# Rotated q and k from one projection each, their halves exchanged by a VectorE shuffle, in a hybrid decoder step on eight cores

### What does this kernel compute?

```python
def rope(x, pos):   # rotate-half over the 64 elements of a head
    x1, x2 = xf[..., :half], xf[..., half:]
    return jnp.concatenate([x1 * cos - x2 * sin, x2 * cos + x1 * sin], axis=-1)

# x: (b, l, 1024); every FFN is 1024 -> 2816 -> 1024, twice per layer
x = x + 0.5 * swiglu(rmsnorm(x, g[0]), w_gate, w_up, w_down)
h = rmsnorm(x, g[1])
q, k, v, gate_b, gate_c, hc = jnp.split(h @ mix_w_in, SPLITS, axis=-1)   # 512, 128, 128, 512, 512, 512
q, k = rope(q, pos), rope(k, pos)
att = sliding_window_attention(q, k, v, sink)      # 8 query heads, 2 key heads, window 128
u = gate_c * hc
conv = w[0] * u[t-2] + w[1] * u[t-1] + w[2] * u[t]  # depthwise, 3 taps
x = x + concat(att, gate_b * conv) @ mix_w_out
x = x + 0.5 * swiglu(rmsnorm(x, g[2]), ...)
```

### What was edited?

q and k are projected once. The columns of each head are ordered 0-15, 32-47, 16-31, 48-63, so that an element and its partner lie 16 partitions apart within 32; a stream shuffle on VectorE reads the projection from PSUM and writes its exchanged copy to SBUF, where it is multiplied by sin. The sum of the two products is on GpSimd. The first convolution tap is a ScalarE activation with a scale. Two of four softmax normalisations, on GpSimd, are a multiply by the scalar and a multiply by 1.0 in one instruction. The cos and sin tables, the cached keys and the host's unpacking follow the new order; weight tiles are 18 and not 23.

```diff
@@ -42,6 +42,9 @@
     Grp(0, 0, 1168, 128, 144, 1168, None, (0, 400, 784, 1168), (0, 1, 2)),
     Grp(1, 1168, 1088, 0, 0, 1024, (1024, 1088), (0, 384, 768, 1088), (3, 0, 1)),
 ]
+
+SWAP = [i ^ 16 for i in range(32)]
+HD_ORDER = np.concatenate([np.arange(0, 16), np.arange(32, 48), np.arange(16, 32), np.arange(48, 64)])
 
...
@@ -170,7 +173,7 @@
     xin = din("xin", [128, KC * TCORE])
     wgu = din("wgu", [4, NJ, 128, 2048])
     wd = din("wd", [4, 8, 2, 128, 1408])
-    wmi = din("wmi", [23, 128, 1024])
+    wmi = din("wmi", [18, 128, 1024])
     wmo = din("wmo", [8, 128, 1024])
     wpl = din("wpl", [128, 2048])
...
@@ -715,32 +712,29 @@
                 def drop(*js):
                     wfree(*[W.pop(j) for j in js])
 
-                def rope_unit(j, jp, s, dst, last, f32_out=None):
+                def rope_unit(j, s, dst, last, f32_out=None):
 
                     n, st = s.n, {}
 
                     def one():
-                        get(j, jp)
+                        get(j)
                         st["a"] = pbank()
                         st["r"] = slots()
                         proj(W[j], s.c0, s.c1, st["a"])
-
-                    def two():
-                        st["b"] = pbank()
-                        proj(W[jp], s.c0, s.c1, st["b"])
                         if last:
-                            drop(j, jp)
+                            drop(j)
 
                     def e1():
-                        tt(rp(st["r"][0], slice(0, n)), st["a"](slice(0, n)), cosT(slice(s.c0, s.c1)), ALU.mult)
-
-                    def e2():
                         r0, r1 = st["r"]
-                        tt(rp(r1, slice(0, n)), st["b"](slice(0, n)), sinT(slice(s.c0, s.c1)), ALU.mult)
-                        tt(dst, rp(r0, slice(0, n)), rp(r1, slice(0, n)), ALU.add)
+                        c = slice(0, n)
+                        a_, o_ = st["a"](c), rp(r1, c)
+                        OP("dve", lambda e: e.stream_shuffle(out=o_.ap, in_=a_.ap, mask=SWAP), [a_], [o_])
+                        tt(rp(r0, c), a_, cosT(slice(s.c0, s.c1)), ALU.mult)
+                        tt(o_, o_, sinT(slice(s.c0, s.c1)), ALU.mult)
+                        tt(dst, rp(r0, c), o_, ALU.add, eng="pool")
                         if f32_out is not None:
                             f32_out(r0, r1)
-                    return [one, two], [e1, e2]
+                    return [one], [e1]
 
                 def k_out(s):
@@ -751,11 +745,11 @@
                     return f
 
                 def k_unit(s):
-                    return rope_unit(8, 9, s, kT(slice(128 + s.c0, 128 + s.c1)), s.idx == 2,
+                    return rope_unit(4, s, kT(slice(128 + s.c0, 128 + s.c1)), s.idx == 2,
                                      k_out(s) if g.i == 1 and s.idx == 2 else None)
 
                 def q_unit(j, s):
-                    return rope_unit(j, 4 + j, s, qT(j, slice(s.c0, s.c1)), s.idx == 2)
+                    return rope_unit(j, s, qT(j, slice(s.c0, s.c1)), s.idx == 2)
 
                 if g.i == 0:
...
@@ -843,7 +837,7 @@
                                 u0, u1, u2 = (uT(i, slice(c0 + d, c1 + d)) for d in range(3))
                             else:
                                 u0, u1, u2 = (usx(i, slice(16 * d, 16 * d + 64)) for d in range(3))
-                            ts(cvt, u0, cs(C_CONVW + 0 * 4 + i), None, ALU.mult)
+                            act(cvt, u0, AF.Copy, scale=cs(C_CONVW + 0 * 4 + i))
                             stt(cvt, u1, cs(C_CONVW + 1 * 4 + i), cvt, ALU.mult, ALU.add)
                             stt(cvt, u2, cs(C_CONVW + 2 * 4 + i), cvt, ALU.mult, ALU.add)
 
@@ -992,7 +986,7 @@
                         elif hp == 2:
                             ts(o_, i_, sc_, None, ALU.mult)
                         else:
-                            OP("pool", lambda e, o_=o_, i_=i_, sc_=sc_: e.tensor_scalar(out=o_.ap, in0=i_.ap, scalar1=sc_.ap, scalar2=None, op0=ALU.mult),
+                            OP("pool", lambda e, o_=o_, i_=i_, sc_=sc_: e.tensor_scalar(out=o_.ap, in0=i_.ap, scalar1=sc_.ap, scalar2=1.0, op0=ALU.mult, op1=ALU.mult),
                                [i_, sc_], [o_])
 
                 def trs(i):
...
@@ -1494,15 +1488,12 @@
     def head(h):
         return r(h * 64, h * 64 + 64)
 
-    def headp(h):
-        return np.concatenate([r(h * 64 + 32, h * 64 + 64), r(h * 64, h * 64 + 32)])
+    def roped(h):
+        return h * 64 + HD_ORDER
 
     for hp in range(4):
-        tiles.append(np.concatenate([head(hp), head(hp + 4)]))
-    for hp in range(4):
-        tiles.append(np.concatenate([headp(hp), headp(hp + 4)]))
-    tiles.append(512 + r(128))
-    tiles.append(512 + np.concatenate([headp(0), headp(1)]))
+        tiles.append(np.concatenate([roped(hp), roped(hp + 4)]))
+    tiles.append(512 + np.concatenate([roped(0), roped(1)]))
     tiles.append(640 + r(128))
     for i in range(4):
         tiles.append(1280 + i * 128 + r(128))
@@ -1573,8 +1564,10 @@
     ang = pos.astype(f32)[:, None] * inv[None, :]
     cosv = np.cos(ang).astype(f32).T
     sinv = np.sin(ang).astype(f32).T
-    cosd = np.concatenate([cosv, cosv, cosv, cosv], 0)
-    sind = np.concatenate([-sinv, sinv, -sinv, sinv], 0)
+    quads = [np.concatenate([cosv[a:a + 16], cosv[a:a + 16]], 0) for a in (0, 16)]
+    cosd = np.concatenate(quads + quads, 0)
+    quads = [np.concatenate([-sinv[a:a + 16], sinv[a:a + 16]], 0) for a in (0, 16)]
+    sind = np.concatenate(quads + quads, 0)
     cst = np.zeros((128, NCST), f32)
     gl = [ln_gain[0, 0], ln_gain[0, 1], ln_gain[0, 2], ln_gain[1, 0], ln_gain[1, 1], ln_gain[1, 2], final_gain]
     for gi, gv in enumerate(gl):
```

More of the change, by code:

```diff
@@ L675, in proj @@
                     mm(bk(slice(0, n)), w(k), H(k, c0, c1), k == 0, k == KC - 1)
[L677 to L681, removed]
             def parts(g, s):
@@ L771, in ch @@
                         def ch(cc=cc, st=st):
-                            get(10)
+                            get(5)
                             st["a"] = pbank()
@@ L775, in ch @@
                                 for k in range(KC):
-                                    mm(st["a"](slice(128 * i, 128 * i + 128)), H(k, c, c + 128), W[10](k), k == 0, k == KC - 1)
+                                    mm(st["a"](slice(128 * i, 128 * i + 128)), H(k, c, c + 128), W[5](k), k == 0, k == KC - 1)
                         def ev(vt=vt, cc=cc, st=st):
@@ L793, in ch2 @@
                             for k in range(KC):
-                                mm(st2["a"](slice(0, 128), p=(0, 64)), H(k, S0, S0 + 64), W[10](k), k == 0, k == KC - 1)
+                                mm(st2["a"](slice(0, 128), p=(0, 64)), H(k, S0, S0 + 64), W[5](k), k == 0, k == KC - 1)
                         if s.idx == 2:
-                            drop(10)
+                            drop(5)
                     def ev2():
@@ L815, in c_ @@
                     def c_():
-                        get(11 + i, 15 + i, 19 + i)
+                        get(6 + i, 10 + i, 14 + i)
                         st["c"] = pbank()
                         st["r"] = slots()
-                        proj(W[11 + i], s.c0, s.c1, st["c"])
+                        proj(W[6 + i], s.c0, s.c1, st["c"])
                     def h_():
                         st["h"] = pbank()
-                        proj(W[15 + i], s.c0, s.c1, st["h"])
+                        proj(W[10 + i], s.c0, s.c1, st["h"])
                     def b_():
                         st["b"] = pbank()
-                        proj(W[19 + i], ms.c0, ms.c1, st["b"])
+                        proj(W[14 + i], ms.c0, ms.c1, st["b"])
                         if s.idx == 2:
-                            drop(11 + i, 15 + i, 19 + i)
+                            drop(6 + i, 10 + i, 14 + i)
                     def e1():
@@ L1614, in _core_inputs @@
         xin=ca(_blocks(xin, XBLK)), cosd=ca(cosd), sind=ca(sind), cst=cst, maskd=ca(maskd),
-        ck=ca(ck), cv=ca(cv), ckT=ca(ck.transpose(2, 0, 1)), cvT=ca(cv.transpose(1, 0, 2)),
+        ck=ca(ck), cv=ca(cv), ckT=ca(ck.reshape(16, 128, 2, 64)[..., HD_ORDER].reshape(16, 128, 128).transpose(2, 0, 1)), cvT=ca(cv.transpose(1, 0, 2)),
         sconv=ca(_rows(sc)), spool=ca(_rows(sp)),
@@ L1655 @@
         if half == 1:
-            k_p[0, b] = r["kp"].T.reshape(128, 2, 64)
+            k_p[0, b][..., HD_ORDER] = r["kp"].T.reshape(128, 2, 64)
             v_p[0, b] = r["vp"].reshape(128, 2, 64)
@@ L1661 @@
         v_s[0, sl, 0:124] = r["vs"].reshape(16, 124, 2, 64)
-        k_s[0, sl, 124:128] = r["ksn"].T.reshape(4, 16, 2, 64).transpose(1, 0, 2, 3)
+        k_s[0, sl, 124:128][..., HD_ORDER] = r["ksn"].T.reshape(4, 16, 2, 64).transpose(1, 0, 2, 3)
         v_s[0, sl, 124:128] = r["vsn"].reshape(4, 16, 2, 64).transpose(1, 0, 2, 3)
```

### What does the profiler show before the change?

One profiled execution on the slowest core, in us unless ns is written; L12 is line 12 of the kernel. 1 busy time (PEld: TensorE's weight loads), 2 busy tenths in 40 slices (PEclk: granted clock), 3 DMA queues, 4 the chain that ended last, 5 costly groups with the idle time before them and its releaser, 6 DMA issues.

```text
span 2428.7 us, 43052 instructions; the slowest of 8 cores (2424.2 to 2428.7 us)
## 1 busy us (share of the span) xinstructions
PE 2356.1 (97%) x15576; PEld 1489.0 (61%) x15576; DVE 897.7 (37%) x1818; ACT 628.6 (26%) x1468; POOL 287.9 (12%) x512
## 2 busy tenths in 40 slices
PE   7999999999999998999999999999999999989998
PEld 3555655666666665666656665556666666656665
DVE  3222577422242235222432238862224322452224
ACT  4111153311121214212231114432111211151111
POOL 1001143001000000001000013400010001020000
PEclk9999999999999999999999999999999999999999
DMA  7548433454555442344663534354343544324442
GB/s 164 81 65 132 61 49 45 70 79 74 75 96 79 75 66 40 67 76 73 115 139 68 90 62 71 52 73 76 65 77 58 83 71 71 65 45 79 68 73 74
DMA packets 68271, 184.84 MB, mean 76 GB/s; under 512 B 9600, under 2 KB 18112, under 8 KB 67776
## 3 DMA queue, kind: packets, MB, share of 16 engines
q0 software_dynamic: 53424, 157.18, 41.1%
q1 hardware_dynamic: 14640, 24.90, 3.8%
HBM read 329.25 MB, written 11.99 MB: 141 GB/s over the span
## 4 chain that ended last, share of the span: by engine, by line
PE 92%; DVE 4%; issue 1%; ACT 1%; DMA 1%; POOL 0%; DVEq 0%; SPq 0%; ACTq 0%; POOLq 0%
PE ps_gupair L359 71%; PE ps_bk L359 21%; DVE sb_hT L380 2%; DVE sb_xs L380 1%; PE ps_bk L363 1%; DMA sb_wring<-wgu 0%; DMA sb_xs<-xin 0%; DVE sb_ovl L375 0%; DVE sb_rp L375 0%; ACT L407 0%; DVE sb_st L971 0%; ACT sb_rp L407 0%; ACT ps_bk L407 0%; DVE sb_reg L372 0%; ACT sb_sqr L407 0%
## 5 line engine op out<-in xcount | busy, mean ns | idle before, releaser
L359 PE MATMUL ps_gupair<-sb_hT,sb_wring 128*128 128x384 bf16 (+4 forms) x8688 | 1335.9, 316 | 13.3 <-DVE sb_xs L380 6.1
L359 PEld LDWEIGHTS ps_gupair<-sb_hT,sb_wring 128*128 128x128 bf16 x8688 | 851.2, 98 | 493.3 <-issue 25.9
L375 DVE TENSOR_TENSOR sb_ovl<-sb_rp,ps_gupair 128x320 bf16<-128x320 f32 (+4 forms) x535 | 282.6, 528 | 970.5 <-PE ps_gupair L359 960.5
L407 ACT ACTIVATE sb_rp<-ps_gupair 128x384 f32<-128x384 f32 (+4 forms) x528 | 248.1, 470 | 993.8 <-PE ps_gupair L359 989.3
L359 PE MATMUL ps_bk<-sb_ovl,sb_wring 128*128 128x384 bf16 (+4 forms) x2304 | 373.3, 315 | 1.8 <-DVE sb_xs L375 1.8
L359 PE MATMUL ps_gupair<-sb_ovl,sb_wring 128*128 128x384 bf16 (+4 forms) x2304 | 373.3, 315 | 1.1 <-DVE sb_xs L380 0.5
L359 PEld LDWEIGHTS ps_bk<-sb_ovl,sb_wring 128*128 128x128 bf16 x2304 | 225.2, 98 | 127.2 <-issue 3.0
L359 PEld LDWEIGHTS ps_gupair<-sb_ovl,sb_wring 128*128 128x128 bf16 x2304 | 225.2, 98 | 126.2 <-issue 1.8
L327 POOL DMA_DIRECT2D sb_wring<-wgu x176 | 93.2, 531 | 1230.9 <-PE ps_gupair L359 1089.9
L407 ACT ACTIVATE sb_rp<-sb_xs 128x384 f32<-128x384 f32 (+4 forms) x192 | 96.4, 502 | 499.8 <-DVE sb_xs L380 499.7
L380 DVE SCALAR_TENSOR_TENSOR sb_hT<-sb_xs,sb_cst,ps_bk 128x384 bf16<-128x384 f32 (+4 forms) x280 | 146.8, 583 | 24.5 <-ACT ps_bk L407 24.4
(11 more groups left out here) (110 smaller groups left out, 820.7 us busy)
## 6 DMA issues: line engine op xcount, KB each, us to landing
sb_wring<-wgu POOLq DMA_DIRECT2D x176, 512.0 KB, 6.4
sb_wring<-wd POOLq DMA_DIRECT2D x128, 352.0 KB, 5.3
sb_wring<-wmi POOLq DMA_DIRECT2D x46, 256.0 KB, 5.4
sb_wring<-wmo POOLq DMA_DIRECT2D x16, 256.0 KB, 5.2
sb_xs<-xin SPq DMA_DIRECT2D x4, 768.0 KB, 17.8
y_main<-sb_xs SPq DMA_DIRECT2D x8, 384.0 KB, 2.4
sb_xs<-xin SPq DMA_DIRECT2D x4, 400.0 KB, 7.6
sb_xs<-xin SPq DMA_DIRECT2D x1, 1536.0 KB, 7.8
```

Of the source, the lines that this page charges most:

```text
L359: OP("pe", lambda e: e.matmul(out.ap, lhsT=lhsT.ap, rhs=rhs.ap, start=start, stop=stop), [lhsT, rhs], [out])
L375: OP(eng, lambda e: e.tensor_tensor(out=out.ap, in0=a.ap, in1=b.ap, op=op), [a, b], [out])
L407: OP("act", lambda e: e.activation(out=out.ap, in_=in_.ap, func=func, **kw), rd, wr)
```

### How long did it take before?

| what | value |
|---|---|
| median of 2 runs | 2430.36 us |
| the profiled execution's own time | 2430.2 us |
| its span on the slowest core | 2428.7 us (cores 2424.2 to 2428.7) |
| granted TensorE clock, mean by core | 0.993 to 0.995 |
| PE busy | 2356.1 us, 97% |
| VectorE (DVE) busy | 897.7 us, 37% |
| ScalarE (ACT) busy | 628.6 us, 26% |
| GpSimd (POOL) busy | 287.9 us, 12% |
| chain that ended last | PE 92%, DVE 4%, issue, ACT and DMA 1% each |
| DMA | 184.84 MB by the queues, mean 76 GB/s |

### What was expected?

The prediction took TensorE to set the pace, VectorE close behind, with PV waiting for VectorE's copy in attention steps. It summed 2430.4 + 11 us, less a little for lighter final steps, and forecast 2440 us, range 2418 to 2454.

### What happened to the run time?

Slower: a run takes 1.3% more time than it did.

The changed kernel takes 2462.65 us (median of 7 runs, lowest 2462.05) against 2430.65 us for the kernel before (median of 6): 32 us more. The ratio is 1.0131, with a 95% interval of 1.0118 to 1.0144. So it is slower, clear of noise, though by less than 2%, and outside the predicted range of 2418 to 2454.

The account below looks back on a forecast made before the run.

Parts of the forecast that it names:

- TensorE sets the pace with VectorE close behind: Both mixer stages: in the 45 us with q and k work, TensorE is busy 43.1 us and VectorE 35.8.
- An attention step of 5.63 us instead of 4.78, and 11 us in all: Attention steps with q/k units: 0.85 us more per step; seven per group lose 0.83 each, 5.5 us per group.
- The step that failed: The final sum: 2430.4 + 11 us, less a little for lighter final steps, with a removed matmul chain priced at 1.48 us.
- I count nothing: Ten units beside the norm, ahead of attention, where VectorE already works 14.4 of 16 us: no gain or loss counted.
- The first three steps: First three of ten attention steps with q/k units per group: little or no copy, together gaining 0.3 us.
- GpSimd and ScalarE off the path: GpSimd sum, about 1.0 us, ends before normalisations are wanted; their form is off the path; convolution tap on ScalarE near zero.
- Steps shrink to VectorE's own sum: Strongest way to the faster side: attention steps of about 4.3 us and early units gaining 1 us each, giving 2412 us.
- the early units: The ten q/k units beside the norm, first part of each group; counted at nothing, 1 us gain each in the faster case.

### Why was the prediction wrong?

**The main cause of the 32 us.** The last work of TensorE in an attention step are the PV matmuls (probabilities times values), which need VectorE's copy of the transposed probabilities. In the steps with a q or k unit the shuffle and two multiplies now stand ahead of that copy, with no chain of matmuls to fill the time. TensorE waits for VectorE there, 12.3 us in all, and because it waits its clock falls to half for a part of these steps, which costs a further 18.6 us net. Shown by two changes to the changed kernel. With a second chain of matmuls put back whose result nobody reads, the order of VectorE's work unchanged, it took 2444.0 us instead of 2462.65, at clock 1.00 where that had been 0.78, and steps at full clock were as long as before, 5.5 us: so 18.6 us are the clock, less what the shorter program saved. (The attention steps lose 23.4 us on core 1, and the part ahead of them gains 5.4.) With the rotation also moved behind the copy of the probabilities it took 2431.7 us, within 1 us of the kernel before: so 12.3 us are the order. The two are not independent costs: with the rotation moved and no second chain it took 2429.5 us. The wait is the root, and the fall of the clock follows from it where nothing else fills the wait.

**"TensorE sets the pace with VectorE close behind."** Right, and what followed from it, that about 35 us of removed TensorE time would bring next to no gain: with the rotation issued behind the copy, the kernel without those matmuls takes 2429.5 us and with them 2431.7.

**An attention step of 5.63 us instead of 4.78, and 11 us in all.** The prediction had the shuffle and both multiplies ahead of VectorE's copy of the transposed probabilities, and PV waiting for that copy. Right in mechanism and nearly in size. A step at full clock took 5.47 us in the changed kernel and mostly 5.5 with the discarded chain, and the order came to 12.3 us. One more 0.5 us operation put ahead of the copy, the sum moved back to VectorE, lengthened most steps by 0.6 us, so work in that place is on the path about one for one.

**The step that failed: the sum has no term for the clock.** It puts the effect of TensorE's new idle time on its own clock at nothing, without a reason, and that effect was 18.6 us net, more than the 11 us forecast for everything. The prediction keeps 1.48 us for a chain and 0.5 to 0.6 us for scores. These are times at the full clock, and the attention rows of the kernel before, with TensorE busy 43.1 of 45 us, show no other. The predicted step itself leaves TensorE working about 3.5 of 5.63 us (an estimate from the same rows). In the changed trace a chain takes up to 2.74 us, the granted clock over 45 us is 0.78, and a step that would last 5.47 us lasts 6.8 to 8.2. The two clock levels and a return to the lower one from idle are what the Trainium skill states on its page "TensorE: Matmul & The Clock Gate", section "Part 1: The HAM clock gate"; its section "A second HAM failure mode: psum-queue depth-cycling" tells of short idle times between groups of matmuls that let the clock go up and down. The trace agrees: levels 1.0 and 0.5 only, alternating through attention, with idle times of 1.9 to 2.5 us in nearly every step that follows the first two.

**"I count nothing" for the part ahead of attention.** Wrong by a few us, and in two directions. VectorE is busy 17.4 of 21 us there, yet the first score came 3 us earlier than before on core 1 (303.8 for 307.0 us), so the removed chains did bring something. The first score before and, in the second fence, after, both on core 1:

```profile
306.96 0.59 PE L359 MATMUL ps_gupair<-sb_maskb,sb_identb 128*128 128x512 bf16 x2 [0.71 <-ACT sb_Vtok L370]
```

```profile
303.81 0.38 PE L362 MATMUL ps_gupair<-sb_maskb,sb_identb 128*128 128x512 bf16 x1 [3.19 <-DVE sb_rp L378]
```

But TensorE now waits 3.2 us for VectorE's rotation just ahead of that score, and it enters attention at the lower clock: the first chain took 2.74 us. The first three steps, which together were to gain 0.3 us, took 16.7 us (5.17, 3.27, 8.24) where they had taken 12.5, so the gain was lost again, and a little more. Not all of this is clock: the third step has a copy to wait for as well, and with the second chain back, at full clock, it took 6.09 us for 5.19. Counting it among the steps that gain is a part of why the order cost 12.3 us and not 11.

**GpSimd and ScalarE off the path.** Right but for small waits: TensorE waits 0.4 us for a normalisation on GpSimd and 0.6 to 0.9 us for ScalarE in the third step of each group. The sum on GpSimd took 0.99 us as priced. The shorter normalisations and the tap on ScalarE alone gave 2431.6 us, no difference. The shuffle, priced at 0.55 us, took 0.58.

**"Steps shrink to VectorE's own sum", the way to the faster side.** This way, 2412 us, had the steps at 4.3 us and the early units gaining 1 us each. With the rotation issued behind the copy the steps did come to 4.47 us, but the kernel took 2429.5 us: about 0.3 us are gained in a full step, and a part is given back to the clock at the start of each group's attention (0.62 and 0.83 in the first 20 us of group one).

### What carries over to other kernels?

When work is taken from TensorE in a stage that it shares with another engine, ask first what its removed chain was covering: here it stood between the transposes and the PV that waits for their copy. Then ask what TensorE's clock does in the new idle time, and price the matmuls at both levels; here the second question was worth more than the first. If the work of the other engine can be issued behind what TensorE waits for, do that before anything is removed; here that one move brought the changed kernel from 2462.65 to 2429.5 us.

### What did the runs show of the hardware?

- 240 matmuls whose result is thrown away made this kernel 18.6 us faster, with the granted clock at 1.00 where it had been 0.78. TensorE's idle times were short, about 2 us per step behind one of 3.2 us, and the clock fell again and again, though two steps in each group kept it; with waits of 0.94 us per 4.47 us step it stayed at 1.00.
- A GpSimd multiply of 128x256 by a per-partition scalar took 1004 ns with one operation and 517 ns with a second one, a multiply by 1.0, in the same instruction.
- While GpSimd added two SBUF tensors (0.99 us), VectorE's addition of two 128x4 SBUF tensors took 0.65 us instead of 0.15; VectorE's copy from PSUM beside it kept its 0.68 us. The Trainium skill, "GPSIMD Engine Reference", section "1. Specifications", says that the SBUF interface is shared and that VectorE instructions with two SBUF inputs contend for it; this agrees. It was off the path here.
- A stream shuffle of 384 f32 columns from PSUM took 0.58 us, about as much as a multiply (0.55), plus a mask load of 0.01 us in front.
